# Normed rows of a large tile in another tile's activation space, and up chunks of a small tile ahead of the joint MLP

### What is the reference?

```python
def hybrid_layer(x, conv_a_buf, lru_buf, h0, ...):
    proj = rms_norm(x, norm1_g) @ w_in                      # 1024 -> 2560
    g_b, g_c, x_a, x_l, g_l = jnp.split(proj, [512, 1024, 1536, 2048], axis=-1)
    c_a, new_conv_a = causal_depthwise_conv(g_c * x_a, conv_a_buf, conv_a_w)
    out_a = g_b * c_a
    c_l, new_lru_buf = causal_depthwise_conv(x_l, lru_buf, lru_conv_w)
    h_seq, h_last = rg_lru(c_l + lru_conv_b, h0, ...)       # gates, then h = a * h + b along time
    out_b = h_seq * jax.nn.gelu(g_l)
    x = x + jnp.concatenate([out_a, out_b], axis=-1) @ w_out
    hm = rms_norm(x, norm2_g)
    x = x + jnp.square(jax.nn.relu(hm @ w_up)) @ w_down     # 1024 -> 4096 -> 1024
    return x, new_conv_a, new_lru_buf, h_last
# 4 prompt streams of 4096 frames from zero state; 32 running streams of 64 frames from given state;
# a final rms_norm of both
```

### What was edited?

M0's first normed rows go to the space of S's activation uS, which is empty until S's up projection; a memset on GpSimd marks the point from which S's activation may be written there. The three hT buffers then serve S, the lean tiles, M0's second norm and M1. S stands second in the chain of tiles (after L0, where it was after L1). Six of S's up chunks run ahead of M0's second norm, once all 20 of M0's projections are issued; their six weight slots are held back and serve M0's part of the same chunks afterwards. The rows of M2 and M3 are loaded one by one, each after another six up chunks of the tile before. A token keeps the conv history halx in the order of the tiles.

```diff
+AHEAD = 6
...
         hTs = [sb("hT%d" % i, [128, 8 * 512], BF16) for i in range(NHT)]
-        hT_b = [Buf("hT%d" % i) for i in range(NHT)]
+        hTs.append(None)
+        hT_b = [Buf("hT%d" % i) for i in range(NHT + 1)]
...
+        hTs[NHT] = uS[:, 0:4096]
...
-        chain = [Ls[0], Ls[1], Ss, Ls[2], Ls[3]] + Ms
+        chain = [Ls[0], Ss, Ls[1], Ls[2], Ls[3]] + Ms
...
-                for j in () if t.lean else (0, 2, 3, 1) if t is Ms[1] else range(t.J):
+                for n, j in enumerate(() if t.lean else (0, 2, 3, 1) if t is Ms[1] else range(t.J)):
                     k, = yield get(P_x)
+                    if t in Ms[2:]:
+                        yield tok("up" + Ms[Ms.index(t) - 1].name, 4 + 6 * n)
...
-                (t.h1,) = yield get(P_hT)
+                if t is Ms[0]:
+                    t.h1 = NHT
+                else:
+                    (t.h1,) = yield get(P_hT)
...
             yield tok("proj" + t.name, t.nproj)
-            if t is not Ss:
+            if t is Ms[0]:
+                yield MSET("pool", uS[:, 0:1], 0.0, uS_b[::4] + [hT_b[NHT]])
+                W.mark("retired")
+            elif t is not Ss:
                 W.put(P_hT, [t.h1])
...
         def g_mlp(t, prev, prio, keep):
-            yield tok("h2" + t.name, t.J)
+            if t is not Ms[0]:
+                yield tok("h2" + t.name, t.J)
             if t is Ms[0]:
                 yield tok("h2S", Ss.J)
+                yield tok("retired")
...
+            def up(q, b):
+                return lambda slot: [lambda e, kc=kc: e.matmul(out=bank_ap(b, q.N), lhsT=slot[:, kc * 128:(kc + 1) * 128],
+                                                               rhs=h_ap(q, True, kc, 0, q.N), start=(kc == 0), stop=(kc == 7))
+                                     for kc in range(8)]
+            ahead = []
+            if t is Ms[0]:
+                yield tok("projM0", 20)
+                for fc in range(AHEAD):
+                    (b,) = yield get(P_bank, 1, 2)
+                    yield PER(8 * 0.11, lambda slot, b=b: ahead.append(slots[-1]) or up(Ss, b)(slot), [hT_b[Ss.h2]], [bank_b[b]],
+                              CH_UP + fc)
+                    slots.remove(ahead[-1])
+                    W.spawn(g_relu(Ss, fc, b), -5)
+                yield tok("h2" + t.name, t.J)
             for fc in range(32):
                 bs = []
-                for q in ts:
+                qs = ts if fc >= len(ahead) else [t]
+                for q in qs:
                     bs += yield get(P_bank, 1, keep)
...
+                if fc < len(ahead):
+                    yield PE(8 * 0.217, up(t, bs[0])(ahead[fc][0]), [hT_b[t.h2], ahead[fc][1]], [bank_b[bs[0]]])
+                    slots.append(ahead[fc])
+                else:
+                    yield PER(8 * sum(0.217 if q.N > 256 else 0.11 for q in qs),
+                              lambda slot, bs=bs, qs=qs: [m for q, b in zip(qs, bs) for m in up(q, b)(slot)],
+                              [hT_b[q.h2] for q in qs], [bank_b[b] for b in bs], CH_UP + fc)
+                for q, b in zip(qs, bs):
                     W.spawn(g_relu(q, fc, b), -5)
+                W.mark("up" + t.name)
```

More of the change, by code:

```diff
@@ L767, in g_mb @@
             if Sq == 1:
+                yield tok(("halx", c), chain_pos[t.name])
                 yield CP("dve", 0.15, T["xb"][:, 0:3], halx[:, 3 * c:3 * c + 3], [halx_b[c]], [xbb])
@@ L795, in g_mb @@
                              [halx_b[c], flag_b], [halx_b[c]])
+            if Sq == 1:
+                W.mark(("halx", c))
             if t.kind == "S":
```

### Where does the old version spend its time?

The page is one execution under the profiler, slowest core; times in us unless marked ns, Lnnn a source line. Parts: engine busy times, 40 slices in busy tenths (PEclk is TensorE's granted clock), DMA queues, the critical chain, the costliest instruction groups (busy, mean ns, idle before and its releaser), DMA issues.

```text
span 955.0 us, 14352 instructions; the slowest of 8 cores (949.9 to 955.0 us)
## 1 busy us (share of the span) xinstructions
PE 848.0 (89%) x4136; PEld 405.5 (42%) x4136; DVE 485.0 (51%) x848; ACT 451.0 (47%) x816; POOL 174.4 (18%) x279
## 2 busy tenths in 40 slices
PE   3676776687579999999999899999999999999997
PEld 1232433333245556544444434444444444444443
DVE  3788678989756952021014577541437853041012
ACT  2877888878638643310015487320448630053111
POOL 5012223012102333400004202000231200033100
PEclk9887888799779999999999899999999999999999
DMA  8999999999945432342449945514774155585532
GB/s 215 233 189 168 150 140 156 165 163 157 131 78 135 125 108 78 101 118 80 122 115 307 283 121 151 147 56 143 216 215 143 56 134 165 154 237 160 150 104 89
DMA packets 69196, 142.38 MB, mean 149 GB/s; under 512 B 8064, under 2 KB 8192, under 8 KB 68096
## 3 DMA queue, kind: packets, MB, share of 16 engines
q1 hardware_dynamic: 49824, 90.26, 33.6%
q0 software_dynamic: 14832, 31.73, 23.0%
q10 hardware_dynamic: 4464, 19.48, 6.9%
HBM read 151.08 MB, written 31.52 MB: 191 GB/s over the span
## 4 chain that ended last, share of the span: by engine, by line
PE 76%; DVE 7%; issue 7%; ACT 5%; DMA 4%; ACTq 0%; DVEq 0%; POOL 0%; POOLq 0%
PE ps L995 25%; PE ps L1022 22%; PE ps L730 11%; PE ps L945 7%; PE ps L726 4%; ACT sb_t_rig L500 3%; PE ps L1014 2%; DMA sb_xsl<-xl 2%; DVE sb_t_xc L511 2%; DMA ys<-sb_xsl 1%; PE ps L654 1%; PE ps L805 1%; DMA sb_xsl<-xs 1%; PE ps L1032 1%; PE ps L677 1%
## 5 line engine op out<-in xcount | busy, mean ns | idle before, releaser
L500 ACT ACTIVATE sb_junk<-sb_xsl 128x1024 bf16<-128x1024 f32 (+1 forms) x54 | 53.4, 990 | 261.0 <-DVE sb_xsl L503 249.4
L995 PE MATMUL ps<-sb_hT,sb_ring 128*128 128x512 bf16 (+1 forms) x840 | 159.9, 349 | 0.3 <-DVE sb_hT L503 0.3
L503 POOL TENSOR_TENSOR sb_uT<-sb_rl 128x512 bf16<-128x512 bf16 x64 | 71.1, 1111 | 402.9 <-ACT sb_stat L500 240.6
L503 DVE TENSOR_TENSOR sb_xsl<-ps,sb_xsl 128x512 f32<-128x512 f32 (+1 forms) x52 | 41.0, 811 | 203.5 <-PE ps L1022 134.6
L500 ACT ACTIVATE sb_rl<-ps 128x512 bf16<-128x512 f32 (+1 forms) x160 | 85.3, 555 | 123.0 <-PE ps L995 98.8
L1022 PE MATMUL ps<-sb_ring,sb_uT 128*128 128x512 bf16 x536 | 127.1, 379 | 0.0
L995 PEld LDWEIGHTS ps<-sb_hT,sb_ring 128*128 128x128 bf16 x840 | 82.6, 98 | 76.3 <-issue 2.8
L995 PE MATMUL ps<-sb_hT,sb_uS 128*128 128x512 bf16 x440 | 100.2, 385 | 0.0
L730 PE MATMUL ps<-sb_hT,sb_ring 128*128 128x512 bf16 x352 | 83.1, 384 | 0.2 <-issue 0.2
L511 DVE SCALAR_TENSOR_TENSOR sb_t_xc<-sb_t_xb,sb_par,sb_t_xc 128x512 f32<-128x512 f32 (+1 forms) x108 | 77.8, 730 | 8.0 <-ACT sb_t_xc L500 6.7
L503 DVE TENSOR_TENSOR sb_uT<-sb_rl 128x512 bf16<-128x512 bf16 x64 | 27.7, 433 | 105.4 <-ACT sb_rl L500 99.8
(11 more groups left out here) (108 smaller groups left out, 1024.4 us busy)
## 6 DMA issues: line engine op xcount, KB each, us to landing
sb_ring<-wscr SPq DMA_DIRECT2D x196, 256.0 KB, 3.0
sb_uS<-wscr SPq DMA_DIRECT2D x120, 256.0 KB, 2.7
wscr<-wall POOLq DMA_DIRECT2D x64, 256.0 KB, 30.6
sb_xsl<-xl ACTq DMA_DIRECT2D x8, 1024.0 KB, 12.8
sb_xsl<-xp ACTq DMA_DIRECT2D x16, 512.0 KB, 11.1
yp<-sb_xsl POOLq DMA_DIRECT2D x10, 512.0 KB, 7.8
sb_uT<-wall POOLq DMA_DIRECT2D x16, 256.0 KB, 42.2
wscr<-sb_uT SPq DMA_DIRECT2D x16, 256.0 KB, 26.1
```

The lines of the kernel that those rows point to most:

```text
L500: return OP("act", dur, lambda e: e.activation(out=out, in_=in_, func=func, **kw), rd_, wr_)
L503: return OP(eng, dur, lambda e: e.tensor_tensor(out=out, in0=in0, in1=in1, op=op), rd_, wr_)
L995: lambda e, kc=kc, q=q, b=b: e.matmul(out=bank_ap(b, q.N), lhsT=slot[:, kc * 128:(kc + 1) * 128], rhs=h_ap(q, True, kc, 0, q.N), start=(kc ...
```

### How fast was the old version?

| what | before |
|---|---|
| time, median of 3 runs | 958.27 us (958.23 to 958.7) |
| profiled execution, its own time | 956.87 us |
| span of its slowest core, core 4 | 955.0 us |
| TensorE (PE) busy | 848.0 us, 89% |
| VectorE (DVE) busy | 485.0 us, 51% |
| ScalarE (ACT) busy | 451.0 us, 47% |
| mean granted TensorE clock, core 4 | 0.946 |
| chain that ended last, by engine | PE 76%, DVE 7%, issue 7%, ACT 5%, DMA 4% |

### What was predicted before the run?

TensorE was taken as the bound from about 300 us, waiting before that on vector and scalar gating work. Terms 5.2 + 5 - 2, about 8 us off 958.3, gave 950.5 us, between 942 and 961.

### Faster or slower?

Change in run time: -1.4%.

The changed kernel takes 945.18 us, the kernel before 958.25 us on the same chip: a ratio of 0.986, with a 95% interval of 0.9841 to 0.988, or 13.1 us less. Some executions run with part of the cores at a lower clock and 20 us or more longer; they are left out, and where too few others remain, the text compares the spans of the cores at undisturbed clock and says "by core spans".

A forecast was written before the change was run, and what follows sets the result against it.

The forecast's parts named there:

- The main cause it named: TensorE idles 18.0 us in the four longest gaps between the first large tile's last projection and its MLP; the change offers work.
- Six up chunks of the small tile ahead, 5.2 us, plus early projections of the second large tile M1, 5 us: added up: Before the first large tile's MLP, both fill TensorE's gaps; the forecast summed them as 5.2 + 5 us saved.
- Two or three projections, about 5 us: Second large tile, normed earlier, projects two or three times early at 1.89 us each; its gating work shares nearly full engines.
- Against that, 2 us of delay by gating work: Before the first large tile's output projection: about 2 us lost to delayed gating, and relus and squares placed ahead.
- The small tile second: zero: Early in the tile chain: may shorten the 23.5 us wait for rows or stall scratch sets behind late weights; counted zero.

### Why the prediction came out right, and where its sum was not the kernel's

The forecast was 950.5 us, between 942 and 961; measured were 945.18 us, 13.1 us below the kernel before. Direction and range held. The main cause it named is shown for about half of the gain: TensorE idled between the first large tile's last projection and its MLP, and the change gives it work there. With no up chunk ahead and with the second large tile's projections held until the first one's second norm is done, the kernel took 951.27 us, 6 us more than the changed one. The rest goes with the freed buffer and came by a way that the forecast did not count.

- *Six up chunks of the small tile ahead, 5.2 us, plus early projections of the second large tile M1, 5 us: added up.* This is the step that failed. The two do not add; they stand in for each other in the same gaps, and they compete for the ring's slots: the chunks hold six of eight. Without the chunks the kernel took 943.95 us, and with the projections held 943.57 us (one execution): either alone could go for nothing. Only where the normed rows of the first large tile M0 went back to an hT buffer, so that no early projection was possible, did the chunks show a price of their own: core spans of 944.3 us with them and 952.8 without (medians, on two chips on which the kernel before had 951.4 and 951.9). That is more than the 5.2 us of their matmuls, for the output projection also ended 3 us sooner (264.7 against 268.1 us): 12 of its 64 matmuls stood ahead of the last wait.
- *Two or three projections, about 5 us.* It was five, 8.65 us.
- *Against that, 2 us of delay by gating work.* The MLP started 5 us later (283.2 against 278.0 us, medians of the cores). Part of the step is right: M0's last projection ended 4 us sooner (229.5 against 233.5 us), but its last gated row was done when it had been before (at 254 to 255 us in both), so the gating gave that lead away. It was not that VectorE and ScalarE were fuller: between 240 and 252 us they were busy for 7.97 and 9.16 us, against 9.35 and 9.84 before (the cores shown). The larger part came behind that row, and the forecast has no term for it. TensorE takes its matmuls in the order of its program, and the early projections stood among M0's output projection and transposes. The third of them waited 2.77 us for its weights: their transfer was issued only at 266.66 us, when the first projection gave back its ring slot, and took 8.63 us to land beside the conversion. Then it ran at the low clock, 3.40 us for eight matmuls instead of 1.89. The last normed row of M0 had been ready since 276.4 us, and its transposes, behind these projections, began at 280.99.
- *The small tile second: zero.* Alone it is zero (958.63 us against 957.48). Taken out of the changed kernel, though, it took the whole gain with it (core spans of about 954 us, against 951 for the kernel before): M0's projections then ended 14 us later, its last gated row was done 13 us later, and a projection of M1 waited 8.77 us for its weights ahead of M0's output projection. A part that is worth nothing alone can be what the others need.
- *Not counted: what the freed buffer brings beside early projections.* Without either filler, 6 us of the gain were left (951.27 against 957.48 us for the kernel before, beside it). With no chunk ahead and M0's rows back in an hT buffer, nothing was left (core spans of 952.8 us, against 951.9 for the kernel before). What the buffer shortens is the time between the output projection and the next row of full matmuls, 6.0 us instead of 10.1 on the cores read, since M1's first norm is done before M0's second norm begins.
- *Not counted: the rows of M2 and M3 loaded one by one.* In the kernel that lost all of its gain this loading was kept, so alone it brings nothing. In the changed kernel it seems to matter: loaded as before, one execution took 950.3 us, and TensorE was busy for 193.2 us between 500 and 700 us instead of 196.4, some 3 us, at the change from M1 to M2. Its size and its reason stay open.

So the forecast of 8 us came near 13 by a sum of which two terms stand in for each other, a delay was too small, and the freed buffer was worth more than its term. That the time lay in the range is in part luck. The 13 us can't be shared out as a sum: what a part is worth here depends on which others are there.

### What carries over to other kernels?

Work offered for one and the same gap is not to be summed: find how long the gap is, and price each filler as if the other were there; taking away one, the other and both tells them apart. Filler on an engine that runs in program order is only free when its own inputs are there: count the buffer slots that are left for its transfers, and look at how long these take in that stretch, not at their median. And a buffer that is freed can be worth more by what it lets finish early (here a norm) than by the work that it was freed for.

### What did the runs show of the hardware?

A 256 KB weight transfer that lands in 2.6 us in the median took 13.36 and 8.63 us while the converting transfers ran beside it and the DMA engines' share was 0.96 and 0.87. TensorE's low clock shows in short stretches: 40 matmuls after gaps of 2.38 and 1.19 us took 11.36 us, against 8.65 at the full rate, with a granted clock of 0.50 in the first 4 us; eight after a wait of 2.77 us took 3.40 instead of 1.89.
